# Up to four passes through the gate-up weights, then through the down weights, in turns 1, 5 and 7 of a mixture of experts

**Trace summary.** One profiled execution on the slowest core, in us unless ns is written; L12 is line 12 of the kernel. 1 busy time (PEld: TensorE's weight loads), 2 busy tenths in 40 slices (PEclk: granted clock), 3 DMA queues, 4 the chain that ended last, 5 costly groups with the idle time before them and its releaser, 6 DMA issues.

```text
span 1223.7 us, 29074 instructions
## 1 busy us (share of the span) xinstructions
PE 1021.1 (83%) x11021; PEld 516.8 (42%) x11022; DVE 303.7 (25%) x810; ACT 206.4 (17%) x389; POOL 7.5 (1%) x19
## 2 busy tenths in 40 slices
PE   5999999988977697978687878787878787887886
PEld 1558778753433243434232434333334242333342
DVE  0665755372211111211111111111211111111111
ACT  2211351041101011111010111101111110101111
POOL 1000000000000000000000000000000000000000
PEclk9999999999988799999998989898989898989888
DMA  8975677678599989899999999999999999999996
GB/s 356 370 250 199 242 275 274 265 290 351 204 426 426 426 332 427 341 428 425 426 426 426 426 426 426 427 425 428 427 428 425 426 427 428 425 426 427 427 425 273
DMA packets 63148, 462.15 MB, mean 378 GB/s; under 512 B 6169, under 2 KB 8261, under 8 KB 29425
## 3 DMA queue, kind: packets, MB, share of 16 engines
q1 hardware_dynamic: 60960, 460.15, 91.2%
q10 hardware_dynamic: 2112, 1.38, 0.4%
q0 software_dynamic: 48, 0.26, 0.1%
HBM read 460.72 MB, written 1.05 MB: 377 GB/s over the span
## 4 chain that ended last, share of the span: by engine, by line
PE 60%; DMA 30%; issue 6%; ACT 2%; SPq 1%; DVE 1%; ACTq 0%; DVEq 0%
DMA places<-in_w_down 25%; PE ps L1524 22%; PE ps L1206 11%; PE ps L1549 9%; DMA places<-in_w_gate_up 4%; PE ps L1272 3%; PE ps L1487 3%; PE ps L1496 3%; PE ps L1302 2%; PE ps L1519 1%; PE ps L1533 1%; ACT work L734 1%; PE ps L1238 1%; PE ps L1411 1%; SPq L481 1%
## 5 line engine op out<-in xcount | busy, mean ns | idle before, releaser
L1524 PE MATMUL ps<-places,featT 128*32 128x512 f32 x3136 | 414.9, 681 | 50.0 <-DMA places<-in_w_gate_up 50.0
L1524 PEld LDWEIGHTS ps<-places,featT 128*32 128x32 f32 x3136 | 110.1, 121 | 312.0 <-issue 224.0
L1549 PE MATMUL ps<-places,work 128*32 128x256 f32 x3136 | 182.4, 381 | 22.7 <-ACT work L734 12.5
L1549 PEld LDWEIGHTS ps<-places,work 128*32 128x32 f32 x3136 | 95.4, 110 | 97.7 <-ACT work L734 24.0
L731 ACT ACTIVATE featT<-featT 128x256 f32<-128x256 f32 x49 | 20.5, 417 | 641.9 <-DVE featT L1155 641.9
L1206 PE MATMUL ps<-featT,places 128*128 128x256 f32 x480 | 107.1, 381 | 0.6 <-DVE featT L819 0.6
L1519 PE MATMUL ps<-work,a_row 96*32 96x512 bf16 x196 | 21.8, 430 | 100.9 <-issue 100.5
L1155 DVE TENSOR_SCALAR featT<-ps 128x256 f32<-128x256 f32 x49 | 20.8, 425 | 327.6 <-PE ps L1524 327.6
L1206 PEld LDWEIGHTS ps<-featT,places 128*128 128x128 f32 x480 | 90.0, 190 | 14.7 <-issue 1.5
L1166 DVE TENSOR_TENSOR sh_row<-ps,g_row 128x256 f32<-128x256 f32 x49 | 20.8, 425 | 265.3 <-PE ps L1549 265.3
L1487 PEld LDWEIGHTS ps<-a_row,modacc 128*128 128x128 bf16 x1200 | 61.3, 98 | 48.4 <-issue 46.3
(11 more groups left out here) (232 smaller groups left out, 676.7 us busy)
## 6 DMA issues: line engine op xcount, KB each, us to landing
places<-in_w_gate_up SPq DMA_DIRECT2D x128, 2048.0 KB, 27.4
places<-in_w_down SPq DMA_DIRECT2D x127, 1024.0 KB, 22.7
places<-in_w_in SPq DMA_DIRECT2D x10, 2048.0 KB, 14.9
places<-in_w_ada SPq DMA_DIRECT2D x8, 2048.0 KB, 10.9
places<-in_w_ada SPq DMA_DIRECT2D x8, 1024.0 KB, 13.7
places<-in_w_o SPq DMA_DIRECT2D x2, 2048.0 KB, 10.3
places<-in_w_conv_out SPq DMA_DIRECT2D x1, 2048.0 KB, 7.9
places<-in_w_attn_out SPq DMA_DIRECT2D x1, 2048.0 KB, 8.0
```

The costliest lines, as they stand in the source:

```text
L1524: ins = pe.matmul(gu_part(g), xg[:, k, :], w[:, :, columns(g)], start=False, stop=(k == KC - 1), skip_group_check=True)
L1549: ins = pe.matmul(ps[group_rows(g), YB, 0:COLS], actT[:, at:at + SLOTS], w[:, c % 2, columns(g)], start=(c == 0), stop=(c == KC - 1), skip ...
```

**Timings so far.**

- time, median of 3: 1229.43 us
- profiled execution: time, span: 1225.5 us, 1223.7 us
- mean granted TensorE clock: 0.932
- TensorE matmuls busy: 1021.1 us, 83%
- hardware DMA queue: 460.15 MB, 91.2% of 16 engines' span
- GB/s by slices of 30.6 us, from slice 11 (about 306 us) on: 204, 426, 426, 426, 332, 427, 341, then 424 to 428 up to the last slice (273)
- scatter of one pass on TensorE (L1496 x16 in the chain): 1.08 us
- transposes of one pass, then the copy by ScalarE (L1533, L734): 0.45 us, 0.39 us
- end of the last down matmul in turn 7: 526.58 us
- gap on TensorE from there to turn 8 ("issue"): 2.78 us
- passes in all: 49

**Task.**

```python
x = x + g1 * hybrid_mixer(h, ...)
h = rms_norm(x, norm2_g) * (1 + sc2) + sh2
logits = h @ w_router + b_router
top_val, top_idx = lax.top_k(logits, 4)
gates = jax.nn.softmax(top_val, axis=-1)
# for each expert e, on the tokens that chose it:
gu = xb @ w_gate_up[e] + b_gate_up[e]          # (1024 -> 2048)
x_glu = jnp.minimum(gu[:, :1024], 7.0)
x_lin = jnp.clip(gu[:, 1024:], -7.0, 7.0)
act = x_glu * jax.nn.sigmoid(1.702 * x_glu) * (x_lin + 1)
y = (act @ w_down[e] + b_down[e]) * g[:, None]  # (1024 -> 1024), added to the token's row
```

**Modification.** In turns 1, 5 and 7 up to four passes of one expert run their gate-up part first, one after the other, and their results are kept side by side in `act_slots`, in SBUF that nothing else uses by then. Then their down parts run, one after the other. ScalarE copies each kept result to `act_v` ahead of its transposes. SyncE takes the counts at which places come free from two tables instead of one, since in a batched turn the last use of the gate-up units and that of the down units lie apart; VectorE makes those tables at the start of its turn 1. Each batched gate-up pass on TensorE ends with a wait for `lin_ready`, and a batched down pass has its scatter first and its transposes of the scatter matrix last. In the other turns, passes are as before, but for the wait for `sgT_ready`, which VectorE now also makes before it builds the scatter matrix. On TensorE, VectorE and ScalarE the first eight turns are straight code ahead of the loop of three turns; before, the loop began at turn 0.

```diff
+BATCH = 4
+BATCHED = (1, 5, 7)
...
+        act_slots = featT[:, 1024:2048]
...
+        def batches(eng, count, gate_up, down):
+
+            with eng.Fori(0, 2) as h:
+                with eng.If(count > h * (BATCH * SLOTS)):
+                    for body in (gate_up, down):
+                        with eng.Fori(0, BATCH) as r:
+                            at = eng.snap(h * (BATCH * SLOTS) + r * SLOTS)
+                            with eng.If(count > at):
+                                body(at, r * COLS)
...
-                        if u % HALF == 0:
+                        was_unit = (u + HALF) % EX_UNITS
+                        if was_unit in (0, HALF, GU_UNITS):
                             if first == 1:
                                 sp.wait_ge(units_before_ready, 1)
+                            if first == 2 and u == 0:
+                                sp.wait_ge(batches_counted, 1)
                             was = turn - 2 if u < HALF else turn - 1
                             was = sp.snap(was) if not fixed else was
-                            before_it = sp.value_load(units_before[0:1, bass.ds(was, 1)] if not fixed
-                                                      else units_before[0:1, was:was + 1], min_val=1,
+                            table = downs_before if was_unit == GU_UNITS else units_before
+                            before_it = sp.value_load(table[0:1, bass.ds(was, 1)] if not fixed
+                                                      else table[0:1, was:was + 1], min_val=1,
                                                       max_val=1 + EX_UNITS * EXPERTS * MOST)
-                            sp.reg_mov(used, before_it + (HALF if u < HALF else 0))
+                            sp.reg_mov(used, before_it + (was_unit if was_unit < GU_UNITS else 0))
...
-                    if u % HALF < HALF - 1 and (first > 1 or first == 1 and u >= HALF):
+                    if u not in (1, HALF - 1, EX_UNITS - 1) and (first > 1 or first == 1 and u >= HALF):
...
+            def gate_up_pass():
+                v = act.snap(n)
+                act.wait_ge(glu_ready, v)
+                act.activation(sig, glu, ACT.Sigmoid, scale=ALPHA).then_inc(sig_ready, 1)
+                evacuate_gather(v + 1)
+                act.reg_add(n, n, 1)
+
+            def down_pass(kept):
+                v = act.snap(m)
+                act.wait_ge(act_kept, act.snap(batched))
+                act.activation(act_v, act_slots[:, bass.ds(kept, COLS)], ACT.Copy).then_inc(act_ready, 1)
+                act.wait_ge(act_T, v)
+                act.activation(actT, ps[:, GU, 0:256], ACT.Copy).then_inc(actT_ready, 1)
+                act.wait_ge(sg_T, v)
+                act.activation(sgT, ps[:, TURN, 0:T], ACT.Copy).then_inc(sgT_ready, 1)
+                act.reg_add(m, m, 1)
+                act.reg_add(batched, batched, 1)
+
             def expert(first, group):
                 turn = act.snap(first + group * 3)
                 if first == 1:
                     act.wait_ge(turns_known, 1)
                 count = act.value_load(counts[0:1, bass.ds(turn, 1)])
-                rounds(act, count, lambda at: one_pass())
+                if first in BATCHED:
+                    act.reg_mov(m, n)
+                    batches(act, count, lambda at, kept: gate_up_pass(), lambda at, kept: down_pass(kept))
+                else:
+                    rounds(act, count, lambda at: one_pass())
...
+            turns(act, expert, alone=8, last=3)
...
+            def gate_up_pass(e, following, count, at, kept):
+                v = dve.snap(n)
+                then_e, then_lo = next_tokens(e, following, count, at)
+                dve.wait_ge(gathered, v)
+                build_onehot(then_e, bass.ds(then_lo, SLOTS))
+                dve.reg_add(units, units, GU_UNITS)
+                dve.wait_ge(w_used, dve.snap(units))
+                gated(v, act_slots[:, bass.ds(kept, COLS)]).then_inc(act_kept, 1)
+                pick_expert(then_e)
+                dve.reg_add(n, n, 1)
+
+            def down_pass(e, at):
+                v = dve.snap(m)
+                dve.wait_ge(sgT_ready, v)
+                build_scatter(e, bass.ds(at + 1, SLOTS))
+                dve.reg_add(units, units, DN_UNITS)
+                dve.wait_ge(w_used, dve.snap(units))
+                dve.tensor_tensor(y, ps[:, YB, 0:COLS], g2_part, ALU.mult).then_inc(y_ready, 1)
+                dve.reg_add(m, m, 1)
+
+            def count_batches():
+
+                sort_step(dve.tensor_scalar(turn_passes, turn_passes, -1.0, None, ALU.add))
+                sort_step(dve.tensor_scalar(turn_passes, turn_passes, BATCH - 1, None, ALU.bitwise_and))
+                for t in BATCHED:
+                    sort_step(dve.scalar_tensor_tensor(out=units_before[:, t:t + 1], in0=turn_passes[:, t:t + 1],
+                                                       scalar=float(-DN_UNITS), in1=units_before[:, t:t + 1],
+                                                       op0=ALU.mult, op1=ALU.add))
+                dve.tensor_scalar(downs_before, sort_row[:, EXPERTS:2 * EXPERTS], EX_UNITS, 1 - DN_UNITS, ALU.mult, ALU.add)\
+                   .then_inc(batches_counted, 1)
...
+            turns(dve, expert, alone=8, last=3)
...
+            def one_pass(first, group):
+                v = pe.snap(n)
+                pe.wait_ge(sgT_ready, v)
+                gate_up(first, group, v)
+                pe.wait_ge(y_ready, v)
+                scatter()
+                pe.wait_ge(act_ready, v)
+                turn_act()
+                turn_scatter(v)
+                down(first, group, v)
...
+            def gate_up_pass(first, group):
+                v = pe.snap(n)
+                gate_up(first, group, v)
+
+                pe.wait_ge(lin_ready, v)
+                pe.reg_add(n, n, 1)
+
+            def down_pass(first, group):
+                v = pe.snap(m)
+                pe.wait_ge(y_ready, v)
+                pe.wait_ge(sgT_ready, v)
+                scatter()
+                pe.wait_ge(act_ready, v)
+                turn_act()
+                down(first, group, v)
+                turn_scatter(v)
+                pe.reg_add(m, m, 1)
...
-            turns(pe, expert)
+                if first in BATCHED:
+                    pe.reg_mov(m, n)
+                    batches(pe, count, lambda at, kept: gate_up_pass(first, group),
+                            lambda at, kept: down_pass(first, group))
+                else:
+                    rounds(pe, count, lambda at: one_pass(first, group))
+
+            turns(pe, expert, alone=8, last=3)
```

More of the change, by code:

```diff
@@ L199, in hybrid_block @@
         sort_row = vec[0:1, 0:2 * EXPERTS]
+        downs_before = sort_row[:, 0:EXPERTS].bitcast(I32)
         many, few = sort_row[:, 2:EXPERTS], sort_row[:, EXPERTS + 2:2 * EXPERTS]
@@ L236, in hybrid_block @@
         units_before_ready = sem("units_before_ready")
+        batches_counted = sem("batches_counted")
         ada_steps = sem("ada_steps")
@@ L326, in hybrid_block @@
         act_ready = sem("act_ready")
+        act_kept = sem("act_kept")
         act_T = sem("act_T")
@@ L737, in one_pass @@
                 act.reg_add(n, n, 1)
+            m = act.alloc_register("act_down_pass")
+            batched = act.alloc_register("act_batched_pass")
+            act.reg_mov(batched, 1)
+            def gate_up_pass():
[14 more added lines that the diff above has]
+                act.reg_add(batched, batched, 1)
             def expert(first, group):
@@ L743, in expert @@
                 count = act.value_load(counts[0:1, bass.ds(turn, 1)])
-                rounds(act, count, lambda at: one_pass())
+                if first in BATCHED:
[3 more added lines that the diff above has]
+                    rounds(act, count, lambda at: one_pass())
             act.wait_ge(routed, 1)
-            turns(act, expert)
+            turns(act, expert, alone=8, last=3)
             for g in (2, 3):
@@ L1136, in _, with next_tokens @@
             further, next_e, next_lo = [dve.alloc_register(f"dve_{name}") for name in ("further", "next_e", "next_lo")]
-            def one_pass(e, following, count, at):
-                v = dve.snap(n)
+            m = dve.alloc_register("dve_down_pass")
+            units = dve.alloc_register("dve_units")
+            def next_tokens(e, following, count, at):
                 dve.reg_mov(next_lo, at + SLOTS)
@@ L1148, in one_pass, with gated @@
                 dve.reg_add(next_e, next_e, further)
[L1149 to L1154, removed]
+                return (dve.snap(next_e, min_val=0, max_val=EXPERTS - 1),
+                        dve.snap(next_lo, min_val=1, max_val=T + 1 - SLOTS))
+            def gated(v, product):
                 dve.tensor_scalar(glu, ps[:, GU, 0:COLS], LIMIT, None, ALU.min).then_inc(glu_ready, 1)
@@ L1162, in one_pass @@
                 dve.wait_ge(sig_ready, v)
```

(51 more changed lines are left out.)

**Forecast.** The weight stream bounds the kernel. Turn 7's end sets the gain: 7.5 us with down parts of 6.3 us, about 16 with 5.8; taking 10 gave 1219.5 us, 1211 to 1227 us in 8 of 10 cases.

**Effect.** Slower: a run takes 0.99% more time than it did.

The changed kernel takes 1239.49 us (median of 7 runs, 1235.04 to 1245.61) against 1229.43 us before (7 runs, 1226.36 to 1232.75). The ratio is 1.0099, with an interval from 1.008 to 1.0119: it is slower, by about 10 us in the medians. The profiled execution took 1235.9 us, which is 10.4 us over that of before; its span is 1234.2 us, and its mean granted TensorE clock 0.933 is the same as before (0.932).

A forecast was written before the change was run, and what follows sets the result against it.

The forecast's parts named there:

- What bounds the kernel: From about 306 us on, the weight stream at 426 GB/s, except three stretches in turns 1, 5 and 7, 26.0 us idle.
- The gate-up part at 9.2 us: In batched turns, each gate-up part takes 9.2 us, so the queue restarts about 10 us earlier, after two of them.
- The down part at 6.3 us: In batched turns, each down part takes 6.3 us, making a batched pass 15.5 us, 1.2 us more than before.
- The sum over the turns: Turn 1 gives back about 6 us, turn 5 another 5; turn 7's last down pass sets the end, gaining 7.5 us.
- The new wait in turn 1: In turn 1, the queue waits 4 us for a down place, leaving about 6 of the 10 us gained.
- The way in which it could end slower: Crossings between inner loops and the extra copy make batched passes 18 us or more, giving 1233 us; slower had 0.08.

**Why the prediction was wrong.**

The prediction was 1219.5 us, 1211 to 1227 us, with 0.75 on faster. The kernel took 1239.5 us. The main cause is the length of the batched down part on TensorE: ScalarE's copy of the scatter matrix, a table load of 1.28 us and its copy of the kept result stand one behind the other between two bursts of down matmuls. Moving the two transposes of the scatter matrix ahead of the down matmuls, and nothing else, took the kernel from 1239.5 us to 1222.3 us (0.9961 of the kernel before). With VectorE making the copy of the kept result and the transposes left where they were, it took 1225.6 us (0.9974), with as many table loads. By the lengths of the bursts added up, this chain accounts for at least 7.6 of the 16.0 us by which TensorE leaves turn 7 earlier with the transposes moved; up to 8.4 us are bursts of matmuls that ran at a higher clock, and whether the chain had lowered it is open.

- **What bounds the kernel: right.** The stream of weights runs at 426 GB/s in both kernels but for stretches in turns 1, 5 and 7. At 560 us the changed kernel had moved 3.9 MB less than the kernel before (the windows' rates, summed), which is 9.1 us at 426 GB/s, and its profiled execution was 10.4 us longer. Up to 510 us the two had moved the same (165.4 and 165.3 MB), so the queue loses its time in turn 7. The prediction had 26.0 us of idle time before the change, from shares of DMA time; by the rates it was 29.1 us, which changes nothing in the argument.
- **The gate-up part at 9.2 us: right.** It took 9.37 us (the bias matmuls of the second and third start at 302.06 and 311.43 us), and the queue's first idle stretch in turn 1 fell from 15.9 to 3.7 us.
- **The down part at 6.3 us: the step that failed.** It took 7.47 us at the full clock in turn 1, and the first down part of that turn 10.0 us (320.0 to 330.0 us). In turn 7 the three took 25.8 us (520.2 to 546.0 us) where the estimate gives 18.9. The estimate added the matmuls, the scatter, the transposes and serial copies, and had no term for a table load. In an unbatched turn the load costs nothing: from the second pass on it runs beside the down matmuls of the pass ahead (at 304.65 us, the burst from 304.32 to 307.98). The diff shows why it can't be in the batched pass: the transposes of the scatter matrix come last there, ScalarE takes its work in order, as its timeline shows, and the load and the copy of the next kept result stand behind the copy of those transposes. With the transposes moved ahead the part took 6.26 us, which is the estimate. The first down part of a turn has no burst ahead of it that could hide the load; at the full clock it took 7.9 us (turn 1 of the kernel with turn 7 not batched).
- **The sum over the turns: the form was right, and its input wasn't.** The prediction said that the last down pass of turn 7 decides, since it frees the place for the ninth unit after the queue's restart, and that TensorE ends the turn near 530 us. Before the change the queue restarted at 515.6 us, and the ninth unit came 8 x 2.46 us later, at 535.3 us (an estimate from these two). In the changed kernel TensorE left the turn at 546.0 us, and the queue stood until 545.0 us, 9.7 us later than that: this is the measured loss of about 10 us. With the transposes moved TensorE left at 530.0 us, the queue stood until 529.4 us, 5.9 us earlier, and the gain was 5.7 us (1222.3 against 1228.0 us), where the sum with a down part of 6.3 us had given 7.5 us.
- **The lateness compounds, which the sum left out.** The new wait in turn 1 was priced at 4 us and was 9.9 us (the windows from 330 to 350 us). So turn 1 gave nothing back in the end: the first gate-up part of turn 5 waited for its weights until 421.4 us, 4.3 us longer than with the transposes moved, and TensorE entered turn 7 8.0 us later than before the change. With turns 1 and 5 batched and turn 7 not, the kernel still took 1240.1 us: TensorE entered turn 7 10.2 us late.
- **The way in which it could end slower was named and priced too lightly.** It asked for 18 us or more a pass, and TensorE some 10 us late. The passes of turn 7 took 18.6 us each (55.9 / 3), TensorE was 19.4 us late, and the time was 1239.5 us instead of the 1233 given for it. It had been put down to the crossings between the loops and the extra copy; the table load between them wasn't seen, though the profile of the kernel before had 49 of them at 1283 ns.
- **Straight code, tables and the extra wait had no term.** Without any batch the changed kernel took 1230.4 us, 1.0023 of the kernel before: 2.4 us (1.2 to 4.5 by the interval).
- **Open: the clock.** Of the nine down bursts in the changed kernel five took 4.75 to 5.86 us instead of 3.66, and in the windows in which they lie the granted clock was 0.66 to 0.93. With the transposes moved two of nine were slow (5.14 and 3.99 us); these and the gate-up bursts make up the 8.4 us named above. With VectorE making the copy, three bursts took 5.35 to 6.19 us, and about half of the 10.1 us by which TensorE left turn 7 earlier were shorter bursts. The transposes moved do not change the gap ahead of the first down burst of a turn, and still that burst took 3.71 us in turn 1, where it had taken 5.86. In the kernel with turn 7 not batched the same code took 3.66 us there, and the kernel was as slow (1240.1 us). So slow bursts differ from trace to trace, and the loss does not hang on the one in turn 1. Ten filler matmuls behind each down burst did not change the time (1239.6 us), but they filled 1.2 us of a gap of 3.8 us, and none stood ahead of the first burst of a turn. How far the longer gaps slow the bursts is not settled.

**What to carry to other kernels.**

When passes are regrouped, write down for each new loop body what each in-order engine does between two bursts of the busiest one, and ask what used to hide each piece: a table load that ran beside a burst of matmuls here came to stand between two. An operation whose result is wanted only in the next pass belongs ahead of the long burst, not behind it. And where a stream is limited by places, the gain of an earlier release ends at the next place that is not released earlier; price that last release by the whole chain up to it, over all the turns in between.

**What the runs showed of the hardware.**

ScalarE loads a table in every pass of the batched down loop, although that loop holds only copies: 1.28 us each (321.17, 331.04 and 338.50 us in turn 1 of the changed kernel). The batched gate-up loop has a load in each pass too, so the experts' passes have 58 loads where the kernel before had 49. With that load and the first copy behind each other the copy began 1.29 us after the load did (331.04 and 332.33 us).

TensorE's clock fell inside batched turns: in the window from 320 to 330 us of the changed kernel the granted clock was 0.66, a stretch that is partly at the lower of its two levels (1.2 and 2.4 GHz), and the down burst in it took 5.86 us, where others took 3.66 us. From 320.0 us to that burst, 4.1 us, TensorE ran only the scatter and two transposes. Between the bursts that follow the gap was 3.8 us with the same work and two transposes more, and they took 3.66 us. So the gap alone does not decide. With turn 7 not batched, the first down burst of turn 1 came after the same work and took 3.66 us (328.64 us). Why only some bursts are hit, these runs don't show.
